# Cached keys of a decoder step turned by VectorE in squares of 32 instead of by TensorE, with query blocks written by ScalarE

**Profiler page.** How to read it: one execution, slowest core, us unless ns; L and a number is a source line. 1 busy time by engine, 2 the same in 40 slices (tenths; PEclk the granted TensorE clock), 3 DMA queues, 4 the chain that set the end, 5 groups by cost and what they waited for, 6 DMA issues and landing times.

```text
span 2982.9 us, 52073 instructions
## 1 busy us (share of the span) xinstructions
PE 2933.0 (98%) x20943; PEld 2751.0 (92%) x20943; DVE 1830.1 (61%) x2600; ACT 1248.4 (42%) x1397; POOL 1025.0 (34%) x560
## 2 busy tenths in 40 slices
PE   8999999999999999999899999999999999999998
PEld 7999999888989899999899999999999888888887
DVE  5544444465222265655488998887775677777664
ACT  5333233355544543344344544555454333333332
POOL 0000000145655510032178988777773011111000
PEclk9999999999999999999999999999999999999999
DMA  6755554676676756669578999999999788988773
GB/s 226 229 166 169 169 164 159 189 228 196 208 263 223 235 169 216 222 189 200 115 186 209 258 244 254 255 299 303 297 257 369 279 327 305 331 321 288 255 268 127
DMA packets 447343, 698.35 MB, mean 234 GB/s; under 512 B 29013, under 2 KB 343829, under 8 KB 419646
## 3 DMA queue, kind: packets, MB, share of 16 engines
q1 hardware_dynamic: 396478, 553.59, 60.2%
q10 hardware_dynamic: 41504, 75.76, 9.1%
q0 software_dynamic: 9216, 67.11, 6.0%
HBM read 629.24 MB, written 63.72 MB: 232 GB/s over the span
## 4 chain that ended last, share of the span: by engine, by line
PE 47%; DMA 2%; DVE 1%; issue 0%; ACT 0%; ACTq 0%; SPq 0%; DVEq 0%
PE banks L2854 8%; PE banks L2852 8%; PE banks L2853 8%; PE banks L2789 7%; PE banks L2796 7%; PE banks L2790 7%; PE banks L2825 2%; DMA peer_u<-in_peer_u_dram 1%; DMA peer_area<-in_peer_u_dram 1%; DVE peer_uT L3056 0%; PE banks L2888 0%; PE banks L2809 0%; DVE peer_keys_T_and_hot_rows L3174 0%; ACT peer_uT_high L2927 0%; DVE peer_area L3047 0%
## 5 line engine op out<-in xcount | busy, mean ns | idle before, releaser
L2900 POOL TENSOR_TENSOR peer_uT_low<-peer_uT,peer_uT_high 128x1024 fp32r<-128x1024 f32 x256 | 615.6, 2428 | 203.5 <-ACT peer_uT_high L2927 202.8
L1205 POOL TENSOR_TENSOR gate_low<-gate_raw,gate_high 128x512 fp32r<-128x512 f32 x192 | 256.4, 1351 | 773.0 <-ACT gate_high L1158 757.3
L2789 PE MATMUL banks<-x_high,peer_uT_high 128*128 128x256 f32 x2048 | 493.1, 284 | 7.3 <-ACT peer_uT_high L2927 7.3
L2790 PE MATMUL banks<-x_low,peer_uT_high 128*128 128x256 f32 x2048 | 488.3, 279 | 0.0
L2789 PEld LDWEIGHTS banks<-x_high,peer_uT_high 128*128 128x128 f32 x2048 | 388.8, 190 | 7.7 <-issue 5.5
L2790 PEld LDWEIGHTS banks<-x_low,peer_uT_high 128*128 128x128 f32 x2048 | 387.8, 189 | 0.0
L281 PE MATMUL banks<-x_low,win_high 128*128 128x288 f32 x1200 | 321.9, 296 | 0.0
L280 PE MATMUL banks<-x_high,win_high 128*128 128x288 f32 x1200 | 321.7, 297 | 0.0
L249 ACT ACTIVATE win_high<-win_raw 128x2048 fp32r<-128x2048 f32 x83 | 159.0, 1915 | 336.3 <-DVEq L241 335.5
L2927 ACT ACTIVATE peer_uT_high<-peer_uT 128x1024 fp32r<-128x1024 f32 x256 | 260.5, 1055 | 78.1 <-DVE peer_uT L3056 77.6
L3056 DVE STREAM_TRANSPOSE peer_uT<-peer_u 128x1024 f32<-128x1024 f32 x192 | 233.7, 1229 | 76.2 <-DMA peer_u<-in_peer_u_dram 53.4
(11 more groups left out here) (453 smaller groups left out, 6379.4 us busy)
## 6 DMA issues: line engine op xcount, KB each, us to landing
win_raw<-in_w_in_dram SPq DMA_DIRECT2D x38, 2048.0 KB, 8.1
peer_u<-in_peer_v_dram SPq DMA_DIRECT2D x64, 1024.0 KB, 5.2
peer_area<-in_peer_v_dram SPq DMA_DIRECT2D x64, 1024.0 KB, 5.6
peer_u<-in_peer_u_dram SPq DMA_DIRECT2D x194, 256.0 KB, 5.8
gate_raw<-in_w_in_dram SPq DMA_DIRECT2D x96, 512.0 KB, 5.6
peer_u<-in_peer_u_dram ACTq DMA_DIRECT2D x190, 256.0 KB, 6.6
w_raw<-in_w_up_ret_dram SPq DMA_DIRECT2D x8, 2048.0 KB, 9.4
w_raw<-in_w_out_dram SPq DMA_DIRECT2D x8, 2048.0 KB, 8.7
```

What stands on the lines that cost most here:

```text
L1205: pool.tensor_tensor(self.low[:, p % 2, c, :, :], self.raw[:, p % 4, :, c * P:(c + 1) * P], self.high[:, p % 2, c, :, :], ALU.subtract).th ...
L2789: pe.matmul(out, UH[:, c, k, :], XH[:, k, 0:DENSE], start=(k == 0), stop=False)
L2790: pe.matmul(out, UH[:, c, k, :], XL[:, k, 0:DENSE], start=False, stop=False)
L2900: pool.tensor_tensor(UL[:, m % 2, part, :], UT[:, m % 2, part, :], UH[:, m % 2, part, :], ALU.subtract).then_inc(low, 1)
```

**Old kernel.**

- median of 3 runs: 2986.11 us (2980.81 to 2986.41)
- span of the profiled execution: 2982.9 us (on one core the profiled execution has no other time beside its span)
- TensorE (PE) busy: 2933.0 us, 98%
- TensorE weight loads (PEld): 2751.0 us, 92%
- VectorE (DVE) busy: 1830.1 us, 61%
- ScalarE (ACT) busy: 1248.4 us, 42%
- GpSimd (POOL) busy: 1025.0 us, 34%
- DMA: 698.35 MB, mean 234 GB/s

**Task.**

```python
def diff_attention(q, k, v, q_pos, k_pos, lam, lam_init, rel_bias, subln_w):
    b, nq = q.shape[:2]
    s = jnp.einsum('bqhd,bkhd->bhqk', q, k).astype(jnp.float32) * (DIFF_HD ** -0.5)
    s = s.reshape(b, DIFF_HEADS, 2, nq, k.shape[1])
    rel = q_pos[:, None] - k_pos[None, :]
    bias = rel_bias.astype(jnp.float32)[rel_bucket(rel)].transpose(2, 0, 1)
    s = jnp.where(rel >= 0, s + bias[None, :, None], -jnp.inf)
    p = jax.nn.softmax(s, axis=-1)
    a = p[:, :, 0] - lam * p[:, :, 1]
    o = jnp.einsum('bhqk,bkhe->bqhe', a, v.astype(jnp.float32))
    o = rmsnorm(o, subln_w) * (1.0 - lam_init)
    return o.reshape(b, nq, DIFF_V_W)

def mem_attention(q, mk, mv):
    b, nq = q.shape[:2]
    s = jnp.einsum('bqhd,bkhd->bhqk', q, mk).astype(jnp.float32) * (MEM_HD ** -0.5)
    p = jax.nn.softmax(s, axis=-1)
    o = jnp.einsum('bhqk,bkhd->bqhd', p, mv.astype(jnp.float32))
    return o.reshape(b, nq, MEM_W)
...
        def diff_sample(q, k, v, l=l, lam=lam, lam_init=lam_init, subln=subln):
            pk = cache_diff_k[l][page_table].reshape(db, past, 2 * DIFF_HEADS, DIFF_HD)
            pv = cache_diff_v[l][page_table].reshape(db, past, DIFF_HEADS, 2 * DIFF_HD)
            k_all = jnp.concatenate([pk.astype(k.dtype), k], axis=1)
            v_all = jnp.concatenate([pv.astype(v.dtype), v], axis=1)
            return diff_attention(q, k_all, v_all, pos_s, k_pos_s, lam, lam_init, rel_bias, subln)
...
        h_s, st_s, k_s, v_s = decoder_layer(h_s, pos_s, state_ret[l], cache_mem_k[l], cache_mem_v[l], diff_sample, lp)
```

**Modification.** The keys of the sample requests are loaded by four DMAs per page, each into 32 partitions: quarter q of the partitions holds, for positions modulo 32, the heads of that quarter. With this placement VectorE's transpose in squares of 32 gives the turned keys at once, straight from SBUF to SBUF. TensorE's turns and the copies out of PSUM are gone. Head widths now lie over the partitions in another order, so the queries and the new keys of the sample tokens are moved once into that order (`SampleRows.move`: 16 small VectorE copies in `diff_prompt`, between the first two heads and the rest, and 16 at the start of `mem_prompt`). ScalarE, which no longer copies keys, writes the query blocks: 8 writes a pair in `diff_sample`, 4 writes for two requests in `mem_sample`. The memory keys are loaded from the same engine's queue as before, also by quarters. The order of the heads in the rows changes, and the constants that pick rows follow it.

```diff
@@ -1322,7 +1334,31 @@
         sp.dma_start(bias, skewed).then_inc(loaded, 16)
 
 
-def diff_prompt(nc, G, Z, OD, v_new, bias, bias_loaded, map_weights, cache, rest, gates):
+class SampleRows:
+
+
+    def __init__(self, st, Z, diff):
+        self.Z = Z
+        self.QK = st.sb("q_and_new_keys", [P, 2, 2, 2, 2, NEW]) if diff else None
+        self.MQ = None if diff else st.sb("mem_q", [P, 4, NEW])
+        (self.moved,) = st.sems("sample_rows_moved")
+
+    def move(self, dve):
+        for q in range(4):
+            out = slice(32 * q, 32 * q + 32)
+            for r in range(4):
+                rows = slice(32 * r, 32 * r + 32)
+                if self.MQ is not None:
+                    dve.tensor_copy(self.MQ[out, r, :], self.Z[rows, MQ + q, SEQ:T]).then_inc(self.moved, 1)
+                else:
+                    both = self.Z[rows, DQ:DQ + 2 * DIFF_HEADS, SEQ:T].rearrange("p (k j) t -> p k j t", k=2)
+                    dve.tensor_copy(self.QK[out, :, r // 2, :, r % 2, :], both[:, :, 2 * q:2 * q + 2, :]).then_inc(self.moved, 1)
+
+    def wait(self, engine):
+        engine.wait_ge(self.moved, after(16))
+
+
+def diff_prompt(nc, G, Z, OD, v_new, bias, bias_loaded, map_weights, cache, rows, rest, gates):
 
     PS, ident, O = (G[k] for k in ("PS", "ident", "O"))
     with ExitStack() as ctx:
...
@@ -1445,6 +1481,7 @@
                 with dve.Fori(0, 2) as h:
                     head(h)
                 last_scales(dve)
+                rows.move(dve)
                 with dve.Fori(2, DIFF_HEADS) as h:
                     head(h)
 
...
@@ -1500,27 +1537,32 @@
         self.pages = st.sb("pages", [1, DEC_BATCH * N_PAGES], I32)
         self.KP, self.VP = KP, VP
         self.page_table = A["page_table"].rearrange("(o b) g -> o (b g)", o=1)
-        self.k, self.v = (A[n][0].rearrange("n t m d -> n t (m d)") for n in ("cache_diff_k", "cache_diff_v"))
+        self.k = A["cache_diff_k"][0].rearrange("n (E e) (q m) d -> n q e E (m d)", E=4, q=4)
+        self.v = A["cache_diff_v"][0].rearrange("n t m d -> n t (m d)")
         (self.pages_loaded,) = st.sems("pages_loaded")
         self.k_loaded, self.v_loaded = (st.sems(f"{w}0", f"{w}1") for w in ("k_loaded", "v_loaded"))
 
     def load_table(self, sp):
         sp.dma_start(self.pages[:], self.page_table).then_inc(self.pages_loaded, 16)
 
-    def load(self, sp, i, s, pool_, buffer, loaded):
+    def page(self, sp, i, s, g):
+        n = i * 4 + s * 2 + g
+        return sp.value_load(self.pages[0:1, n:n + 1], min_val=0, max_val=self.v.shape[0] - 1)
+
+    def load_keys(self, sp, i, s):
         for g in range(N_PAGES):
-            n = i * 4 + s * 2 + g
-            page = sp.value_load(self.pages[0:1, n:n + 1], min_val=0, max_val=pool_.shape[0] - 1)
-            sp.dma_start(buffer[:, s, g, :], pool_[page]).then_inc(loaded[s], 16)
-
-    def load_keys(self, sp, i, s):
-        self.load(sp, i, s, self.k, self.KP, self.k_loaded)
+            page = self.page(sp, i, s, g)
+            for q in range(4):
+                sp.dma_start(self.KP[32 * q:32 * q + 32, s, g, :].rearrange("p (E c) -> p E c", E=4),
+                             self.k[page, q]).then_inc(self.k_loaded[s], 16)
 
     def load_values(self, sp, i, s):
-        self.load(sp, i, s, self.v, self.VP, self.v_loaded)
-
-
-def diff_sample(nc, G, Z, OD, v_new, bias_new, bias_own, row_weights, cache, KVT, kvt_loaded, gates):
+        for g in range(N_PAGES):
+            page = self.page(sp, i, s, g)
+            sp.dma_start(self.VP[:, s, g, :], self.v[page]).then_inc(self.v_loaded[s], 16)
+
+
+def diff_sample(nc, G, Z, OD, v_new, bias_new, bias_own, row_weights, cache, rows_, KVT, kvt_loaded, gates):
 
 
 
...
+        (zeroed, kT_ready, q_ready, scores_done, biased, soft, exps, probs, p_turned,
          aT_ready, o_done, o_ready, pick_loaded, values_act, values_dve, picked, new_done) = st.sems(
-            "zeroed", "k_turned", "kT_act", "kT_dve", "q_ready", "scores_done", "biased", "soft", "exps",
+            "zeroed", "kT_ready", "q_ready", "scores_done", "biased", "soft", "exps",
             "probs", "p_turned", "aT_ready", "o_done", "o_ready", "pick_loaded", "values_act", "values_dve", "picked", "new_done")
-        q_blocks = QB[:].rearrange("p b (f c) -> p b f c", f=FT)
 
...
@@ -1578,12 +1620,16 @@
 
             @block.scalar
             def _(act):
-                def turn_keys(i):
+                def queries(i):
                     act.wait_ge(scores_done, after(i))
+                    for q in range(4):
+                        part = slice(32 * q, 32 * q + 32)
+                        for m in range(2):
+                            at = q * 8 + m * DEC_SEQ
+                            act.activation(QB[part, :, 4 * m:4 * m + 4, at:at + DEC_SEQ],
+                                           QP[part, 4 * m:4 * m + 4, i * 8:i * 8 + 8].rearrange("p f (s t) -> p s f t", s=2),
+                                           ACT.Copy, scale=DIFF_HD ** -0.5).then_inc(q_ready, 1)
                     for s in range(2):
-                        for j in (0, 2):
-                            act.wait_ge(k_turned, after(i * 8 + s * 4 + j + 1))
-                            act.activation(KTT[:, s, 2 * j:2 * j + 2, :], PS[:, j, :].rearrange("p (f t) -> p f t", f=2), ACT.Copy).then_inc(kT_act, 1)
                         gates.act(act, TICKS_DIFF_SAMPLE[s])
 
                 def attend(i, more=True):
...
@@ -1614,17 +1662,13 @@
 
             @block.vector
             def _(dve):
-                def queries_and_keys(i):
+                def turn_keys(i):
                     dve.wait_ge(scores_done, after(i))
                     for s in range(2):
-                        for m in range(2):
-                            rows = slice(m * DIFF_HD, (m + 1) * DIFF_HD)
-                            dve.tensor_scalar(q_blocks[rows, s, :, m * DEC_SEQ:(m + 1) * DEC_SEQ],
-                                              Z[rows, DQ:DQ + FT, ds(i * 8 + SEQ + s * DEC_SEQ, DEC_SEQ)],
-                                              DIFF_HD ** -0.5, None, ALU.mult).then_inc(q_ready, 1)
-                        for j in (1, 3):
-                            dve.wait_ge(k_turned, after(i * 8 + s * 4 + j + 1))
-                            dve.tensor_copy(KTT[:, s, 2 * j:2 * j + 2, :], PS[:, j, :].rearrange("p (f t) -> p f t", f=2)).then_inc(kT_dve, 1)
+                        dve.wait_ge(k_loaded[s], after(i * 128 + 128))
+                        for g in range(N_PAGES):
+                            dve.transpose(KTT[:, s, :, g * P:(g + 1) * P].rearrange("p c (E e) -> p E c e", E=4),
+                                          KP[:, s, g, :].rearrange("p (E c i) -> p E c i", E=4, i=32)).then_inc(kT_ready, 1)
 
                 def attend(i, more=True):
                     dve.wait_ge(scores_done, after(i + 1))
...
@@ -1676,36 +1719,21 @@
             def _(pe):
                 def scores(i):
                     for s in range(2):
-
-                        pe.wait_ge(k_loaded[s], after(i * 32 + 32))
-                        for j in range(4):
-                            if j % 2 == 0:
-                                pe.wait_ge(kT_act, after(i * 4 + 2 * s + j // 2 - 1))
-                            else:
-                                pe.wait_ge(kT_dve, after(i * 4 + 2 * s + j // 2 - 1))
-                            for f in range(2):
-                                for g in range(N_PAGES):
-                                    ft = 2 * j + f
-                                    last = pe.transpose(PS[:, j, f * PAST + g * P:f * PAST + (g + 1) * P],
-                                                        KP[:, s, g, ft * P:(ft + 1) * P], ident[:])
-                            last.then_inc(k_turned, 1)
                         gates.pe(pe, TICKS_DIFF_SAMPLE[s])
 
-                    pe.wait_ge(q_ready, after(i * 4 + 4))
-                    pe.wait_ge(kT_act, after(i * 4 + 4))
-                    pe.wait_ge(kT_dve, after(i * 4 + 4))
+                    pe.wait_ge(q_ready, after(i * 8 + 8))
+                    pe.wait_ge(kT_ready, after(i * 4 + 4))
                     pe.wait_ge(biased, after(i * 2))
                     tiles = [(s, half, slice((2 * s + half) * TILE, (2 * s + half + 1) * TILE)) for s in range(2) for half in range(2)]
                     for r in range(FT // 2):
-                        def queries(s, half):
-                            first = half * (FT // 2) * (TILE + 8) + r * TILE
-                            return QB[:, s, first:first + TILE]
+                        def slot(half):
+                            return (r // 2) * 4 + half * 2 + r % 2
 
                         for s, half, rows in tiles:
-                            pe.matmul(PS[rows, 4, 0:PAST], queries(s, half), KTT[:, s, half * (FT // 2) + r, :], start=(r == 0),
+                            pe.matmul(PS[rows, 4, 0:PAST], QB[:, s, slot(half), :], KTT[:, s, half * (FT // 2) + r, :], start=(r == 0),
```

(121 more changed lines are left out.)

19 lines of the change are left out of this document (8 added, 11 removed).

**Effect.** The edit hardly moved the run time (+0.22%).

The changed kernel takes 2991.66 us (median of 19 runs, 2985.03 to 2993.12) against 2984.73 us for the kernel before, measured beside it: a ratio of 1.0022, 95% interval 1.0016 to 1.0028. It is slower by about 7 us, where 15 us less was forecast.

A forecast was written before the change was run, and what follows sets the result against it. The prediction took TensorE to bound the sample stages. From 2986 us it took off 23.2 us of turns and added 4 us for the moves and 3 us of DMA waiting: 2970 us, range 2960 to 2982.

The forecast's parts named there:

- the bound of the sample stage: Sample stages: TensorE, busy 92.99 of 93.00 us between 827 and 920 us, so removing its work there shortens the kernel directly.
- A mean share of 0.79: Sample stage: the DMA engines are already kept busy for 0.79 of the time, at 266 GB/s.
- The term for the DMAs: Sample stage: the same bytes in less time, keys in smaller pieces and needed earlier; 3 us of waiting.
- The way in which the prediction said that the time could end slower: Quarter key loads much slower; three later pairs and both memory groups wait some 6 us each; about 2997 us; slower 0.06.
- The moves: Prompt stage: 16 row moves before the third head, 0.2 to 0.3 us each, delay TensorE by about 4 us.
- The turns: TensorE turns removed: 128 in the differential stage, 15.4 us, and 64 in the memory stage, 7.8 us; together 23.2 us.
- VectorE's turns: Sample stages: four transposes of a pair, 4.9 us, nearly all hidden in two TensorE gate ticks, some 6 us.
- ScalarE's query blocks: Query blocks written by ScalarE: expected to hide as well, with no time given for them.

**Why the prediction was wrong.**

**The main cause.** The forecast was 2970 us; measured were 2991.7 us, mainly because the keys of a page are written by four DMAs of 32 partitions each, which cost 12.1 us against one DMA into all 128 partitions. With only these loads replaced by four DMAs of the same 128 KB and the same 1 KB pieces into all 128 partitions, and the row moves out of the way, the kernel took 2976.2 us; with the loads of the change, it took 2985.2 us. (In the kernels with other key loads than the change's, the keys lie in the wrong places; they time the loads and are not usable kernels.) The reverse holds too: the kernel before with nothing but the quarter loads went from 2983.8 to 2993.1 us. While quarter loads run, the DMA engines are busy all the time at mostly 182 to 242 GB/s; in the kernel whose DMAs are of the same number and size, but into 128 partitions, it is mostly 340 to 436 GB/s. The Trainium skill, in "SBUF — State Buffer", section "Door 1: The DMA port swizzle (why `[64,N]` ≈ `[32,N]`)", says that partitions 0 to 31 reach 8 of the 16 ports on the DMA side of SBUF, and gives about 218 GB/s as the limit of such a transfer against 436 GB/s for 128 partitions. The plateau in the trace, 222 GB/s on average over 12.5 us with other loads among the quarter loads, agrees with it. That the ports are the mechanism is the page's reading; the runs show the dependence on the number of partitions.

**What bounds the stage.** The prediction took TensorE as the bound of the sample stage, since it was busy for 92.99 of 93.00 us. That was right for the kernel before, and right where nothing is late: from the third to the fourth pair, the scores come every 25.6 us instead of every 29.0. But the DMA engines, 79% busy on average, were already fully busy for 15 us at a stretch, at 342 to 416 GB/s, as the first eleven slices of the kernel before from 845 to 900 us show (1.4 us each):

```profile
DMA  9999999999920017999999999999934800057899
GB/s 377 366 386 394 372 379 416 365 390 344 342 93 12 0 42 301 331 226 381 328 369 399 387 395 387 409 411 358 346 119 108 283 3 0 0 48 274 328 247 292
```

A mean share of 0.79 was read as room. With the keys at about half the rate, the traffic of pairs two and three comes late. In the changed kernel TensorE stood still 5.66 us for the turned keys of the second pair, which themselves waited for their loads. Behind that, ScalarE waited 24.6 us for gate weights, and TensorE stood still 2.05 us for those splits and 2.30 us for a copy that ScalarE makes behind them; the granted clock was at the half level for part of the time after the first and the last of these waits. So the scores of pairs two and three came 2.3 and 5.3 us later after those before them than they did with TensorE's own turns, and the 3.4 us that each undisturbed pair gains were lost as well.

**The term for the DMAs was mis-sized.** The prediction allowed 3 us for smaller pieces and an earlier need. Quarters against whole pages measured 12.1 us (2985.2 and 2973.1 us). The term put this down to smaller pieces, and that step was wrong: pieces of 1 KB instead of 4 KB cost nothing when they go to all partitions (2973.0 us), while quarters cost 7.7 us even with whole rows (2980.8 us). Of the 12.1 us, 9.0 are the 32 partitions (2985.2 against 2976.2 us, with DMAs of the same number, size and pieces), and 3.0 may be the four DMAs instead of one (2976.2 against 2973.1 us, intervals that overlap). The earlier need was real and stood beside that: even with whole pages TensorE waits 3.67 us for the second pair, and then runs at a granted clock of 0.50 for 5 us. Against undisturbed pairs, the second and third cost 3.75 and 2.75 us more there, 6.5 us together. So in place of 3 us there were 18.6. The way in which the prediction said that the time could end slower, quarter loads that run much slower, was the one that happened, with 2997 us for it; ending slower was given a chance of 0.06. It was right in its cause and not in its places: it had three pairs and both memory groups wait, and only pairs two and three did. The memory keys are loaded by quarters in every changed kernel here, and no run takes that out alone; the trace shows no price for it, as the memory prompt stage, in which they are loaded, took 70.2 us before and after, and the memory sample stage became 5.0 us shorter.

**The moves were mis-sized, but rightly placed.** The prediction expected 4 us of waiting at the first scores of the third head, from 16 copies at 0.2 to 0.3 us. They took 5.93 us (0.37 us each), TensorE waited 6.18 us, and the granted clock had a mean of 0.83 in the 20 us around it. With the moves behind the last head the kernel took 6.5 us less (2985.2 us). There they took 8.02 us, and TensorE did not wait for them.

**The turns were worth less than their busy time.** The prediction took off 23.2 us, the sum of the busy times of the 192 turns. Where nothing disturbs, a pair got shorter by 3.45 us for its 32 turns (busy for 3.85 us), which makes 20.7 us for all 192, an estimate from the differential pairs.

**VectorE's turns were hidden, as expected.** Four of them take 4.6 us, and with keys in time, as for the first and the fourth pair, TensorE does not wait for them. **ScalarE's query blocks were not all hidden,** though the prediction expected it: in the memory stage they stand behind two table loads and two long functions, and TensorE waited 2.8 us for them in two waits, where it had waited 1.2 us for copies before.

Together: -20.7 (turns) + 6.5 (moves) + 12.1 (quarter loads) + 6.5 (keys needed earlier, with the half clock) + 1.6 (query blocks) = +6.0 us, against +6.9 us measured. The moves and the quarter loads are differences of medians, the others come from single traces. In the traces the sample stage is 9.4 us shorter with whole pages than with quarters, where the medians say 12.1 us, and it begins up to 3 us apart in kernels with nearly the same code ahead of it; so 1 to 3 us are open in a term, and the close sum is in part luck.

**What to carry to other kernels.**

Before a layout change replaces one DMA into 128 partitions by several into 32, look at how much the DMA engines have to move in the same stretch, slice by slice and not as a mean, and count the quarter loads at about half the rate; the price shows up in other loads of the same engines too, here the gate weights, and from there in whatever stands behind them in an engine's queue. Look at what the bounding engine itself waited for: 20 us of such waits on ScalarE cost TensorE 0.7 us in one kernel here, and 24.6 us cost it 4.4 us in another. Work that is taken off the bounding engine is worth its effect on the distance between two starts, not its busy time, and a new wait of that engine can cost twice, once as idle time and once at the lower clock behind it, as the waits of 3.67 and 6.18 us did here. One-time copies belong where their engine is idle anyway: the same 16 copies cost 6.5 us in front of a wait, and behind the last head TensorE waited for none of them.

**What the runs showed of the hardware that was not expected.**

- DMAs into 32 partitions, with other loads among them, held the DMA engines fully busy (a share of 1.12 in the profile's count) while mostly 182 to 242 GB/s went through; with 128 partitions and DMAs of the same number and size it was mostly 340 to 436 GB/s.
- The size of the contiguous pieces, 1 KB or 4 KB, made no difference for DMAs into all partitions (2973.0 and 2973.1 us). Into 32 partitions it may make some (2985.2 and 2980.8 us, intervals that overlap).
- A copy of 32x128 elements on VectorE took 0.37 us in one place and 0.50 us in another, at least half of what a copy of 128x512 from PSUM took (0.69 us); 32x32 elements took 0.22 us (16 in 3.54 us). With a quarter of the elements per partition, and in a quarter of the partitions, the copy was not nearly four times as fast.
